# Key and value chunks of an encoder block: steps moved under them, and work moved from GpSimd to ScalarE, VectorE and TensorE

## The chip, the cores and the metric

The kernel runs on the 8 cores of one Trainium2 chip. Each core computes 64 of the 512 tokens and there is no exchange between cores. The metric is device time in microseconds of the slowest core. Engines are named as in the profile: PE is TensorE, DVE is VectorE, ACT is ScalarE, POOL is GpSimd, SP is SyncE, which here only issues transfers.

## The reference

The input x is 1 x 512 x 2048 in float32, all weights are float32. What is computed:

```
h  = RMSNorm(x);  z = h @ W_in + b_in        (2048 x 8192; columns: q 1024, k 512, v 512, conv u 1024, conv gate 1024, branch gates 4096)
A  = attention(rope(RMSNorm(q)), rope(RMSNorm(k)), v) @ W_attn_o     (8 query heads, 4 KV heads, 128 wide, over all 512 tokens)
C  = silu(LayerNorm(depthwise_conv31(u * sigmoid(ug)) + b)) @ W_conv_o
x  = x + (sigmoid(g_A) * A + sigmoid(g_C) * C) @ W_out
x  = x + (silu(dwconv3(h2 @ W_gate) + b) * (h2 @ W_val)) @ W_down,   h2 = RMSNorm(x)   (W_up 2048 x 11264, W_down 5632 x 2048)
y  = RMSNorm(x)
```

Rotation (rope) turns pairs of neighbouring elements of each head by angles from the token's row and column in a grid. The mean squares of all 512 tokens are needed for keys and values, those of the core's own tokens (64, with neighbours 66, with the convolution's reach 96) for the rest.

## The kernel before, in words

**Weights in chunks.** Every weight matrix is cut into chunks of 128 partitions x 2048 (1.049 MB). There are 228 of them in a fixed order: 64 of W_in (16 "glu" for the conv branch, 4 k, 8 q, 4 v, 32 gate), 8 + 8 of the two branch outputs (MIX), 16 of W_out (OUT), 132 of the feed forward in 11 rounds of 4 gate, 4 value and 4 down chunks. The order begins with 4 glu and one k, four times over, then 4 q and one v, twice, then the gate chunks with the last two v among them. So chunks 4, 9, 14, 19 are keys and 24, 29, 34, 39 values ("KV chunks").

**Three steps for each chunk.** Products are made to float32 accuracy out of rounded halves. ACT writes the rounded half w_high (L779, split, three buffers, so that chunk c+3 waits until PE has finished chunk c, semaphore chunk_used). DVE subtracts it from the raw chunk and writes w_low over it (L1071). PE multiplies (L1361 three: 12 matmuls for the core's own tokens; L1386 kv_chunk: 48 matmuls for all 512; L1373 two: 8 matmuls).

**The stream.** SP issues the transfers in order (L523 load). A chunk has a slot from plan_ring, and the transfer waits until the chunk that lay there before is used. There are 5 ring slots, two in the room of the gates (up to chunk 21), one in the room of the conv product, and later ones that come free when the keys' operands, values and attention buffers are done. x comes transposed (kv_x, four pieces of 1.049 MB) after the third glu chunk of each four.

**The order of everything else.** Each engine runs one list in order. Steps are put at numbers of chunks (GLU_DVE_AT, CONV_AT, K_DVE_AT, TURN_K_AT, Q_DVE_AT, SCORES_AT, ...): the step stands on its engine behind the split of that chunk, on PE behind its matmuls. An engine that waits there holds back its next split.

**Keys.** Just before the split of a k chunk ACT writes four kv_high (L802), just after it the squares of the same four pieces (L812); POOL adds the squares up (L624), each square waits for the sum before the last; DVE writes kv_low (L1090) behind the squares and ahead of its own split. After chunk 19 PE sums over partitions (L1498), POOL takes the root (L606), DVE evacuates the keys (L1189), ACT squares them (L894), DVE sums the squares, POOL takes the root, DVE scales (L1198, L1200), POOL rotates in 24 steps (L646 to L651), PE transposes (L1407 turn_k), ACT stores. Queries go the same way (L1206, L912, L1211, POOL L665 to L670, L1423).

**Conv branch, norm, mixing, feed forward.** The convolution over 31 taps is a product (L1156) and a reduction (L1160) on DVE for each of 8 tiles of channels, one of them behind each split from chunks 16 and 25 on. POOL adds the bias, and has the large steps of the layer norm (L693 to L702), the sum of the gated halves (L710 mix_m), and the three taps of the feed forward's convolution in six operations (L736 to L741); ACT's Silu (L1000) waits for these.

## Time and profile before

| | us |
|---|---|
| median of 3 runs | 862.54 (861.34 to 862.98) |
| the profiled execution, its own time | 861.97 |
| its span on the slowest core (3) | 860.2 |
| spans of the eight cores | 852.8 to 860.2 |
| busy PE, DVE, ACT, POOL | 719.9, 662.1, 524.8, 277.4 |
| moved by DMA | 249.50 MB, mean 290 GB/s |

The span runs from the first to the last instruction of the core. Busy time is the union of an engine's instructions. PE's matmuls overlap, so one lasts about 0.4 us while they start 0.22 us apart. An entry such as "[8.64 <-DVE w_low L1071]" is idle time of the engine just before the instruction, and what ended it.

### The profile page before, as it was taken

The page shows a single profiled execution, that of the slowest core. Times are in us where ns is not written, and L with a number is a line of the kernel's source. Part 1 is how long each engine was busy: PE and PEld are TensorE (multiplying, and loading weights), DVE is VectorE, ACT ScalarE, POOL GpSimd, SP SyncE. Part 2 cuts the span into 40 slices and gives each one's busy share as a digit, 9 for nine tenths or more (in the row PEclk, how much of TensorE's full clock was granted, in tenths as well). Part 3 has the DMA queues.
Part 4 walks back from the last instruction along what each step waited for, and adds up shares of the span by engine and source line. Part 5 has one row for each costly group of instructions (what it writes and reads, how often), then busy time and mean ns, then how long its engine had stood idle before and what let it go on. Part 6 is the DMA issues. An engine that isn't in the chain of part 4 may idle for free.

```text
span 860.2 us, 7966 instructions; the slowest of 8 cores (852.8 to 860.2 us)
## 1 busy us (share of the span) xinstructions
PE 719.9 (84%) x3062; PEld 477.5 (56%) x3062; DVE 662.1 (77%) x418; ACT 524.8 (61%) x465; POOL 277.4 (32%) x158
## 2 busy tenths in 40 slices
PE   3595785877999999999999899898797987878865
PEld 2374563654676566655565556564565655545543
DVE  4646469689864888889899779787887877778775
ACT  5533535223444767867688768567685676666665
POOL 2202102249960203013433552350523505043242
PEclk9787987989999999999999999998999999999997
DMA  8994736249689999999999999999999999999992
GB/s 250 322 338 159 224 103 210 72 125 287 210 261 306 318 327 295 310 337 344 347 336 334 344 339 346 336 344 341 346 334 341 342 346 335 344 341 343 338 275 50
DMA packets 37757, 249.50 MB, mean 290 GB/s; under 512 B 4465, under 2 KB 5299, under 8 KB 8371
## 3 DMA queue, kind: packets, MB, share of 16 engines
q1 hardware_dynamic: 36544, 245.12, 85.9%
q10 hardware_dynamic: 1175, 3.87, 1.6%
q8 instruction: 24, 0.39, 0.2%
q14 instruction: 14, 0.11, 0.0%
HBM read 248.45 MB, written 0.52 MB: 289 GB/s over the span
## 4 chain that ended last, share of the span: by engine, by line
PE 42%; POOL 15%; DVE 14%; DMA 10%; ACT 10%; issue 8%; SPq 1%; DVEq 0%; POOLq 0%; ACTq 0%
DVE w_low L1071 9%; PE bank L1368 9%; PE bank L1369 9%; PE bank L1370 9%; ACT w_high L779 6%; DMA w_raw<-w_up_dram 4%; DMA w_raw<-w_down_dram 4%; PE bank L1396 3%; PE bank L1397 3%; PE bank L1398 3%; POOL f_sum L738 2%; POOL f_sum L736 2%; DMA w_raw<-w_in_dram 2%; POOL f_tap L739 2%; PE bank L1382 2%
## 5 line engine op out<-in xcount | busy, mean ns | idle before, releaser
L1071 DVE TENSOR_TENSOR w_low<-w_raw,w_high 128x2048 fp32r<-128x2048 f32 x223 | 525.9, 2374 | 159.4 <-ACT w_high L779 158.0
L779 ACT ACTIVATE w_high<-w_raw 128x2048 fp32r<-128x2048 f32 x223 | 423.8, 1911 | 199.1 <-PE bank L1370 92.6
L1368 PE MATMUL bank<-w_high,loc_high 128*66 128x512 f32 (+1 forms) x224 | 92.5, 413 | 29.3 <-DVE w_low L1078 14.9
L736 POOL TENSOR_TENSOR f_sum<-f_near,par 128x256 f32<-128x256 f32 x11 | 27.8, 2526 | 238.1 <-ACT f_near L990 238.1
L1368 PE MATMUL bank<-w_high,h_high 128*66 128x512 f32 x176 | 75.6, 430 | 31.8 <-DVE w_low L1071 31.6
L1369 PE MATMUL bank<-w_low,loc_high 128*66 128x512 f32 (+1 forms) x224 | 91.1, 407 | 0.0
L1382 PE MATMUL bank<-w_high,u_pair 128*128 128x512 f32 x176 | 75.4, 428 | 18.7 <-DVE w_low L1071 18.0
L1370 PE MATMUL bank<-w_high,loc_low 128*66 128x512 f32 (+1 forms) x224 | 90.9, 406 | 0.0
L1396 PE MATMUL bank<-w_high,kv_high 128*128 128x512 f32 x128 | 56.4, 441 | 40.6 <-DVE w_low L1071 38.1
L1382 PE MATMUL bank<-w_high,h_pair 128*128 128x512 f32 x176 | 72.9, 414 | 10.9 <-DVE w_low L1071 10.6
L1369 PE MATMUL bank<-w_low,h_high 128*66 128x512 f32 x176 | 74.2, 422 | 0.0
L1370 PE MATMUL bank<-w_high,h_low 128*66 128x512 f32 x176 | 74.2, 421 | 0.0
L1383 PE MATMUL bank<-w_low,u_pair 128*128 128x512 f32 x176 | 70.5, 401 | 0.0
L1383 PE MATMUL bank<-w_low,h_pair 128*128 128x512 f32 x176 | 70.0, 398 | 0.0
L1368 PEld LDWEIGHTS bank<-w_high,loc_high 128*66 128x66 f32 (+1 forms) x224 | 33.5, 150 | 51.2 <-DVE w_low L1071 17.2
L1368 PEld LDWEIGHTS bank<-w_high,h_high 128*66 128x66 f32 x176 | 26.1, 148 | 56.8 <-DVE w_low L1071 28.7
L1382 PEld LDWEIGHTS bank<-w_high,u_pair 128*128 128x128 f32 x176 | 34.0, 193 | 41.7 <-DVE w_low L1071 22.2
L1396 PEld LDWEIGHTS bank<-w_high,kv_high 128*128 128x128 f32 x128 | 27.1, 212 | 49.3 <-DVE w_low L1071 40.2
L1397 PE MATMUL bank<-w_low,kv_high 128*128 128x512 f32 x128 | 54.4, 425 | 0.0
L1398 PE MATMUL bank<-w_high,kv_low 128*128 128x512 f32 x128 | 54.3, 424 | 0.0
L1382 PEld LDWEIGHTS bank<-w_high,h_pair 128*128 128x128 f32 x176 | 33.5, 190 | 26.7 <-DVE w_low L1071 15.8
L624 POOL TENSOR_TENSOR x_acc<-x_acc,x_sq 128x512 f32<-128x512 f32 x14 | 18.9, 1349 | 88.1 <-ACT x_sq L812 88.1
(190 smaller groups left out, 1044.6 us busy)
## 6 DMA issues: line engine op xcount, KB each, us to landing
w_raw<-w_up_dram SPq DMA_DIRECT2D x88, 1024.0 KB, 33.1
w_raw<-w_in_dram SPq DMA_DIRECT2D x63, 1024.0 KB, 11.9
w_raw<-w_down_dram SPq DMA_DIRECT2D x40, 1024.0 KB, 33.7
w_raw<-w_out_dram SPq DMA_DIRECT2D x16, 1024.0 KB, 19.0
w_raw<-w_attn_o_dram SPq DMA_DIRECT2D x8, 1024.0 KB, 6.6
...
```

What stands on the lines that cost most here:

```text
L624: pool.tensor_tensor(x_acc[:, :], first, x_sq[:, k % 2, :], ALU.add).then_inc(x_accumulated, 1)
L736: pool.tensor_tensor(f_sum[:, :, :], f_near[:, :, 1:1 + OWN], tap(1), ALU.mult)
L779: act.activation(high, w_raw[s][:, :], ACT.Copy).then_inc(high_split, 1)
L1071: dve.tensor_tensor(low[:, :], raw[:, :], high, ALU.subtract).then_inc(low_split, 1)
L1368: pe.matmul(ps, high[:, k0 + kk, :], wh, start=start, stop=False)
L1369: pe.matmul(ps, high[:, k0 + kk, :], wl, start=False, stop=False)
L1370: ins = pe.matmul(ps, low[:, k0 + kk, :], wh, start=False, stop=stop)
L1382: pe.matmul(ps, both, w_high[:, c % N_HIGH, part], start=first and kk == 0, stop=False)
L1383: ins = pe.matmul(ps, both, w_low[RING_SLOT[c]][:, part], start=False, stop=last and kk == KQ - 1)
L1396: pe.matmul(ps, kv_high[:, k, tok], wh, start=k == 0, stop=False)
L1397: pe.matmul(ps, kv_high[:, k, tok], wl, start=False, stop=False)
L1398: ins = pe.matmul(ps, kv_low[:, k, tok], wh, start=False, stop=k == KD - 1)
```

## The change

The order of the chunks stays. What is done and where changes so:

- **x.** Squares come from x with tokens on partitions: four new transfers x_tok of 1.049 MB (load_xtok, after chunks 4, 7, 14, 16), squared by ACT with a sum along the row (x_square at 6, 11, 16, 17). The second transfer waits for the rotation tables on POOL, whose inputs lie in its room. POOL's sums, and PE's sum over partitions, are gone. kv_high and kv_low stand behind the splits of chunks 2, 6, 11, 16 (KV_AT) and wait for no square; the transposed pieces are loaded behind chunk 1 and ahead of chunks 5, 10, 15.
- **Keys, queries.** ACT squares heads one by one with the sum as its second output, and scales the keys (k_squares, k_norms, q_squares). The gains are multiplied into the rotation tables by POOL at the start (rope_k, rope_q). DVE rotates: the keys in two halves of six operations on 512 elements a partition (rotate_k at 26), the queries in six (rotate_q behind the split of 32). turn_k stands at 26 and 28, in banks 4 and 5.
- **Conv.** Multiplications and reductions are put under the KV chunks: tiles at 16, 21, 26, 31, 36. ACT adds the bias, squares the deviations, and applies gain and bias of the norm in its Silu, by tile. DVE subtracts the mean and scales.
- **Attention.** Starts one chunk earlier; ACT multiplies the probabilities by the inverse sum. The values are stored at 42 and 43 in place of 41 and 42.
- **Mixing.** PE adds the two gated halves while it transposes them (turn_m); mix_m is gone.
- **Feed forward.** The taps are 12 operations of 64 columns on DVE in each round (ffn_taps, behind the split at offset 6 from the round's first value chunk).
- **Slots.** Seven ring slots in place of five and the two of the gates; the gates lie in two parts in the keys' operand room. Early slots are those of the conv product (to chunk 12) and of the attention buffers (to 26). The number of slots in the feed forward is 17, as before.

The diff, cut to its core:

```diff
-N_RING = 5
+N_RING = 7
...
-GLU_DVE_AT = (6, 11, 16, 20)
-GLU_PRODUCT_AT = (13, 21)
-GLU_SIGMOID_AT = (13, 21)
-TURN_C_AT = (13, 22)
-C_STORE_AT = (16, 25)
-CONV_AT = (16, 25)
-K_DVE_AT = 22
-TURN_K_AT = 31
-Q_DVE_AT = 30
-TURN_Q_AT = 36
-V_STORE_AT = 41
-
-SCORES_AT = 38
-MAX_AT = SCORES_AT + N_HIGH
+GLU_DVE_AT = (6, 11, 16, 21)
+GLU_SIGMOID_AT = (12, 22)
+GLU_PRODUCT_AT = (12, 22)
+TURN_C_AT = (12, 22)
+C_STORE_AT = (15, 25)
+CONV_AT = (16, 16, 21, 21, 21, 21, 26, 26, 31, 31, 31, 36, 36, 36, 36, 36)
+CONV_BIAS_AT = (28, 40)
+
+KV_AT = (2, 6, 11, 16)
+X_SQUARE_AT = (6, 11, 16, 17)
+X_LOAD_AFTER = (4, 7, 14, 16)
+X_MS_AT = 19
+K_EVACUATE_AT = 22
+K_SQUARE_AT = (23, 24)
+K_MS_AT = 25
+K_NORM_AT = 26
+K_ROPE_AT = 26
+TURN_K_AT = (26, 28)
+KT_STORE_AT = (29, 31)
+Q_DVE_AT = 31
+TURN_Q_AT = 31
+QT_STORE_AT = 34
+GATE_LOAD_AT = 28
+V_STORE_AT = 42
+
+SCORES_AT = 37
...
+            def load_xtok(t):
+                if t >= 2:
+                    sp.wait_ge(x_squared, t - 1)
+                if t == 1:
+                    sp.wait_ge(k_rope_gained, 4)
+                    sp.wait_ge(rope_gained, 4)
+                sp.dma_start(x_tok[t % 2][:, :], x_all[P * t:P * t + P, :]).then_inc(xtok_loaded[t], 16)
+
             for c, (kind, n, q) in enumerate(ORDER):
                 group = {"glu": GLU_GROUPS[n % DQ], "k": K_G, "v": V_G, "q": Q_G + n, "gate": GATE_G + n}[kind]
+                if kind == "glu" and n > 0 and q == 0:
+                    load_xt(n)
                 load(c, w_in[group, q])
-                if kind == "glu" and q == 2:
-                    load_xt(n)
+                if c == 1:
+                    load_xt(0)
+                if c in X_LOAD_AFTER:
+                    load_xtok(X_LOAD_AFTER.index(c))
...
+            def x_square(t):
+                act.wait_ge(xtok_loaded[t], 16)
+                if t == 0:
+                    act.wait_ge(loc_squared, KQ)
+                act.activation(x_tok[t % 2][:, :], x_tok[t % 2][:, :], ACT.Square,
+                               accum_out=x_ss[:, t:t + 1]).then_inc(x_squared, 1)
+
+            def k_squares(n):
+                act.wait_ge(k_evacuated, 2 * n + 2)
+                for t in range(2 * n, 2 * n + 2):
+                    for h in range(KV_HEADS):
+                        u = KV_HEADS * t + h
+                        act.activation(k_sq[:, u, :], k_tok[:, t, HD * h:HD * h + HD], ACT.Square,
+                                       accum_out=k_ss[:, u:u + 1]).then_inc(k_squared, 1)
+
+            def k_norms():
+                act.wait_ge(k_rstd_ready, 1)
+                for t in range(TT):
+                    for h in range(KV_HEADS):
+                        part = k_tok[:, t, HD * h:HD * h + HD]
+                        act.activation(part, part, ACT.Copy,
+                                       scale=k_rstd[:, KV_HEADS * t + h:KV_HEADS * t + h + 1]).then_inc(k_normed, 1)
+
+            def q_squares():
+                act.wait_ge(q_evacuated, 2)
+                act.wait_ge(chunk_used, ATT_FREE)
+                for h in range(HEADS):
+                    act.activation(q_sq[0:MIX, h, :], q_tok[0:MIX, HD * h:HD * h + HD], ACT.Square,
+                                   accum_out=q_ss[0:MIX, h:h + 1]).then_inc(q_squared, 1)
+
+            def conv_bias(b):
+                for tile in range(4 * b, 4 * b + 4):
+                    act.wait_ge(conv_summed, tile + 1)
+                    act.activation(conv[:, tile, :], conv[:, tile, :], ACT.Identity,
+                                   bias=col("conv_b", tile)).then_inc(conv_ready, 1)
+
+            def dev_square():
+                act.wait_ge(dev_ready, 1)
+                act.activation(conv_tap[:, :, :], conv[:, :, :], ACT.Square).then_inc(dev_squared, 1)
+
+            def normalise(h):
+                act.wait_ge(row_inv_ready, h + 1)
+                p = probs[0:MIX, h % 2, :]
+                act.activation(p, p, ACT.Copy, scale=row_inv[0:MIX, h:h + 1]).then_inc(probs_ready, 1)
...
-                dve.wait_ge(x_squared, k + 1)
...
+            def rotate(x0, x1, factors, temps):
+                a, b, d = temps
+                dve.tensor_tensor(a, x0, factors[0], ALU.mult)
+                dve.tensor_tensor(b, x1, factors[1], ALU.mult)
+                step(dve.tensor_tensor(d, x0, factors[2], ALU.mult))
+                dve.tensor_tensor(x0, a, b, ALU.subtract)
+                step(dve.tensor_tensor(x1, x1, factors[3], ALU.mult))
+                return dve.tensor_tensor(x1, x1, d, ALU.add)
+
+            def rotate_k(n):
+                ts = slice(2 * n, 2 * n + 2)
+                dve.wait_ge(k_rope_gained, 4)
+                dve.wait_ge(k_normed, TT * KV_HEADS)
+                if n > 0:
+                    dve.wait_ge(k_roped, n)
+                pairs = k_tok[:, ts, :].rearrange("p t (h j two) -> p t h j two", h=KV_HEADS, two=2)
+                factors = [rope_k[:, f, ts, :].unsqueeze(2).to_broadcast([P, 2, KV_HEADS, HALF]) for f in range(4)]
+                rotate(pairs[:, :, :, :, 0], pairs[:, :, :, :, 1], factors,
+                       [buf[:, :, :, :] for buf in k_rope]).then_inc(k_roped, 1)
...
                     glu_evacuate(GLU_DVE_AT.index(i))
+                if i in KV_AT:
+                    for k in range(KQ * KV_AT.index(i), KQ * KV_AT.index(i) + KQ):
+                        kv_low_of(k)
...
+            def ffn_taps(r):
+                dve.wait_ge(fnear_stored, 2 * r + 2)
+                if r > 0:
+                    dve.wait_ge(u_ready, r)
+                for k, before in ((1, 0), (0, 1), (2, 2)):
+                    for f in range(KQ):
+                        out, near = f_sum[:, f, :], f_near[:, f, k:k + OWN]
+                        w = col("ffn_w", FFN_K * (KQ * r + f) + k)
+                        if before == 0:
+                            ins = dve.tensor_scalar(out, near, w, col("ffn_b", KQ * r + f), ALU.mult, ALU.add)
+                        else:
+                            if f == 0:
+                                dve.wait_ge(f_tapped, 2 * KQ * r + KQ * before)
+                            ins = dve.scalar_tensor_tensor(out=out, in0=near, scalar=w, in1=out, op0=ALU.mult,
+                                                           op1=ALU.add)
+                        ins.then_inc(taps_ready if before == 2 else f_tapped, 1)
...
-                turns(n % 2, MIX, [mix_m[0:MIX, n % 2, P * k:P * k + P] for k in range(KQ)]).then_inc(m_turned, 1)
+                for k in range(KQ):
+                    out = bank[n % 2][:, MIX * k:MIX * k + MIX]
+                    for part in (mix_a, mix_c):
+                        ins = pe.matmul(out, part[0:MIX, n % 2, P * k:P * k + P], ident[0:MIX, 0:MIX],
+                                        start=part is mix_a, stop=part is mix_c)
+                ins.then_inc(m_turned, 1)
```

## Rows read from the trace of the kernel before

**Rows 1.** The page's slices: HBM rate in GB/s, 40 slices of 21.5 us.
```profile
GB/s 250 322 338 159 224 103 210 72 125 287 210 261 306 318 327 295 310 337 344 347 336 334 344 339 346 336 344 341 346 334 341 342 346 335 344 341 343 338 275 50
```

**Rows 2.** Stretches: length, busy us of each engine (instructions), granted clock, DMA share, GB/s.
```profile
43.00:275.00 232.00, 187.54 (x763) 135.28 (x764) 166.00 (x89) 89.42 (x78) 87.46 (x51) 0.89 0.66 207
275.00:358.00 83.00, 81.94 (x421) 51.33 (x420) 68.20 (x69) 63.36 (x70) 12.19 (x6) 1.00 0.95 311
358.00:400.00 42.00, 41.94 (x188) 24.68 (x187) 38.71 (x25) 30.88 (x20) 8.75 (x2) 1.00 1.00 334
400.00:800.00 400.00, 348.40 (x1461) 225.99 (x1460) 326.50 (x181) 279.85 (x220) 142.73 (x71) 0.96 1.00 341
```

**Rows 3.** Waits of SyncE's queue: us in total, times, longest.
```profile
SPq L545 <- PE bank L1398: 140.6, 8, 23.4
```

**Rows 4.** ScalarE in order of time: start, length, instruction, idle before; splits c+3 of KV chunks.
```profile
56.37 1.92 ACT L779 ACTIVATE w_high<-w_raw 128x2048 fp32r<-128x2048 f32 x1 [13.59 <-PE bank L1398]
...
90.05 1.92 ACT L779 ACTIVATE w_high<-w_raw 128x2048 fp32r<-128x2048 f32 x1 [14.56 <-PE bank L1398]
...
124.97 1.92 ACT L779 ACTIVATE w_high<-w_raw 128x2048 fp32r<-128x2048 f32 x1 [13.17 <-PE bank L1398]
...
159.07 1.91 ACT L779 ACTIVATE w_high<-w_raw 128x2048 fp32r<-128x2048 f32 x1 [7.64 <-PE bank L1398]
...
193.90 1.92 ACT L779 ACTIVATE w_high<-w_raw 128x2048 fp32r<-128x2048 f32 x1 [13.14 <-PE bank L1398]
...
224.06 1.92 ACT L779 ACTIVATE w_high<-w_raw 128x2048 fp32r<-128x2048 f32 x1 [1.01 <-PE bank L1398]
...
251.38 1.92 ACT L779 ACTIVATE w_high<-w_raw 128x2048 fp32r<-128x2048 f32 x1 [9.12 <-PE bank L1398]
...
275.11 1.27 ACT L869 ACTIVATE v_tok<-bank,x_rstd 128x512 f32<-128x512 f32 x2 [9.77 <-PE bank L1398]
```

**Rows 5.** Order of time, ScalarE and TensorE, ahead of chunk 9.
```profile
71.26 0.63 ACT L812 ACTIVATE x_sq<-kv_x 128x512 f32<-128x512 f32 x1 [1.37 <-POOL x_acc L624]
...
76.05 0.79 PE L1396 MATMUL bank<-w_high,kv_high 128*128 128x512 f32 x1 [8.64 <-DVE w_low L1071]
```

**Rows 6.** Stretches at the start of chunk 9 and behind it.
```profile
76.00:81.50 5.50, 5.45 (x13) 4.29 (x14) 5.06 (x3) 0.00 (x0) 0.00 (x0) 0.50 0.01 3
...
82.00:89.00 7.00, 7.00 (x32) 5.75 (x32) 0.00 (x0) 0.00 (x0) 0.00 (x0) 1.00 0.01 2
```

**Rows 7.** Order of time of SyncE's queue, when chunks 75 to 78 are issued.
```profile
358.69 2.77 SPq L545 DMA_DIRECT2D w_raw<-w_conv_o_dram  x3
```

**Rows 8.** Groups of VectorE by line and shape: busy us, mean ns, idle before.
```profile
L1071 DVE TENSOR_TENSOR w_low<-w_raw,w_high 128x2048 fp32r<-128x2048 f32 x223 | 525.9, 2374 | 159.4 <-ACT w_high L779 158.0
...
L1090 DVE SCALAR_TENSOR_TENSOR kv_low<-kv_x,par,kv_high 128x512 fp32r<-128x512 f32 x16 | 27.5, 1722 | 11.4 <-ACT x_sq L812 11.4
...
L1156 DVE TENSOR_TENSOR conv_prod<-c_near,par 128x2046 f32<-128x2046 f32 x8 | 20.6, 2571 | 0.0
...
L1160 DVE TENSOR_REDUCE conv<-conv_prod 128x66 f32<-128x2046 f32 x8 | 18.2, 2273 | 0.0
...
L1252 DVE TENSOR_TENSOR mix_a<-bank,gates 66x512 f32<-66x512 f32 x4 | 2.7, 680 | 0.0
...
L1286 DVE SCALAR_TENSOR_TENSOR h_low<-bank,par,h_high 128x66 fp32r<-128x66 f32 x16 | 3.4, 274 | 0.0
```

**Rows 9.** Groups of ScalarE and GpSimd by line and shape.
```profile
L858 ACT ACTIVATE o_high<-bank,par 128x66 fp32r<-128x66 f32 x8 | 2.4, 297 | 0.0
...
L646 POOL TENSOR_TENSOR k_rope<-k_tok,rope_cs 128x256 f32<-128x256 f32 x4 | 8.8, 2204 | 5.0 <-DVE k_tok L1200 4.7
...
L649 POOL TENSOR_TENSOR k_tok<-k_rope,k_rope 128x256 f32<-128x256 f32 x4 | 3.0, 741 | 0.3
...
L606 POOL TENSOR_TENSOR k_rstd<-k_ms,neg_half 128x16 f32<-128x16 f32 x1 | 4.9, 4876 | 12.6 <-DVE k_ms L1095 12.6
```

**Rows 10.** Order of time of ScalarE in the last round, its wait for the taps.
```profile
832.75 0.42 ACT L1000 ACTIVATE f_sum<-f_sum 128x256 f32<-128x256 f32 x1 [4.72 <-POOL f_sum L741]
```

More of the change, by code:

```diff
@@ L219 @@
 PROD_FREE = max(c for c in range(MIX_C) if RING_SLOT[c] == PROD_SLOT) + 1
+ATT_FREE = max(c for c in range(MIX_C) if RING_SLOT[c] == ATT_SLOT) + 1
 assert RING_SLOT[FIN_C] not in RING_SLOT[FIN_C + 1:]
@@ L302, in build @@
         m_low = at("m_low", [KD, MIX], F32R, r_loc + KD * MIX * 4)
-        x_sq = at("x_sq", [2, SEQ], F32, r_k)
-        x_acc = at("x_acc", [SEQ], F32, r_k + 2 * SEQ * 4)
+        x_tok = [at(f"x_tok{b}", [D], F32, (r_k, r_kt)[b]) for b in range(2)]
         k_tok = at("k_tok", [TT, ATTN_KV], F32, r_k)
@@ L416, in build @@
         loc_summed = sem("loc_summed")
+        xtok_loaded = [sem(f"xtok_loaded{t}") for t in range(TT)]
         x_squared = sem("x_squared")
[L418 to L419 removed]
         meansq_ready = sem("meansq_ready")
@@ L872, in c_silu @@
                 act.wait_ge(c_normed, 1)
-                act.activation(conv[:, :, :], conv[:, :, :], ACT.Silu).then_inc(c_swished, 1)
-                act.wait_ge(c_swished, 1)
+                for tile in range(KC):
+                    act.activation(conv[:, tile, :], conv[:, tile, :], ACT.Silu, bias=col("ln_b", tile),
+                                   scale=col("ln_g", tile)).then_inc(c_swished, 1)
+                act.wait_ge(c_swished, KC)
                 act.activation(c_high[:, :, 0:OWN + 1], conv[:, :, 1:MIX], ACT.Copy).then_inc(c_high_ready, 1)
@@ L879, in _ @@
             act.wait_ge(gain_loaded, 16)
-            for i, (kind, n, q) in enumerate(ORDER):
-                if kind == "k":
-                    kv_highs(q)
+            for i in range(MIX_C):
                 split(i)
@@ new lines, in q_evacuate, with rotate_q @@
+            def q_evacuate(n):
+                dve.scalar_tensor_tensor(out=q_tok[0:MIX, block_cols(n)], in0=bank[6 + n][0:MIX, :],
+                                         scalar=x_rstd[0:MIX, TT:TT + 1], in1=b_qk[0:MIX, block_cols(n)],
+                                         op0=ALU.mult, op1=ALU.add).then_inc(q_evacuated, 1)
+            def rotate_q():
+                dve.wait_ge(rope_gained, 4)
+                dve.wait_ge(q_squared, HEADS)
+                pairs = q_tok[0:MIX, :].rearrange("p (h j two) -> p h j two", h=HEADS, two=2)
+                factors = [rope_q[0:MIX, f, :].unsqueeze(1).to_broadcast([MIX, HEADS, HALF]) for f in range(4)]
+                rotate(pairs[:, :, :, 0], pairs[:, :, :, 1], factors,
+                       [buf[0:MIX, :, :] for buf in q_rope]).then_inc(q_roped, 1)
@@ L1168, in _ @@
+            for i in range(MIX_C):
                 split(i)
```

366 lines of the change are left out of this document (144 added, 222 removed).

## The prediction

> **What bounds the kernel now.** I read the page's slices first, then the stretches, the waits of the load queue, and last ScalarE's order of time. The slices of HBM rate fall into two halves: from slice 13 on the core draws about 340 GB/s, before that it swings between 72 and 338 [rows 1]. The stretches say the same with the engines beside it: from 400 to 800 us DMA is busy all the time at 341 GB/s while TensorE has 52 us idle, from 43 to 275 us it moves only 207 GB/s [rows 2]. So the end is set by the weight stream, and the time lost is where the stream stood still: 232 x (1 - 207/341) = 91 us. The stream stood still because its slots were not free. Its queue waited 140.6 us for the last matmul of the eight key and value chunks alone [rows 3]. So the pace of those chunks sets the stream before 275 us.
>
> ScalarE's splits mark that pace, for the split of chunk c+3 waits for TensorE to finish c. The eight marks [rows 4] put the ends of the K and V chunks 4, 9, 14, 19, 24, 29, 34, 39 at 56.4, 90.1, 125.0, 159.1, 193.9, 224.1, 251.4 and 275.1 us. A warm matmul takes 7.0/32 = 0.22 us [rows 6]; with small gaps 0.225, so a plain chunk of 12 is 2.7, a K or V chunk of 48 is 10.8, and a block of four plain and one K chunk 21.6. The blocks take 34 to 35 us each up to chunk 24. What fills them is seen in [rows 5]: ahead of each K chunk ScalarE's squares wait for GpSimd's sums (1.37 idle and 0.63 of work, a pitch of 2.0, four times), VectorE's kv_low waits for the squares, TensorE stands 8.6 us, and its first 5.5 us after that run at a granted clock of 0.50, the 1.2 GHz level, before it is at 1.00 again, 2.4 GHz [rows 6].
>
> After chunk 39 TensorE is busy 81.9 of 83 us [rows 2]; nothing there but its own work counts.
>
> From which point does the stream carry the end? The queue issues chunks 76 to 78 in one go when 75 has got the slot of chunk 62, at 358.7 [rows 7]; from there DMA runs at 334 and then 341 GB/s without a break [rows 2]. Everything later is 1.049 MB a chunk at 341, 3.08 us, and compute has to keep that pace only. So the time after is the time before, less what chunk 62 is used earlier, less what the tail gives.
>
> **Part 1, squares from token-major x, kv_high and kv_low two chunks ahead of their K chunk.** The 15 sums on GpSimd, 16 squares and their waits go. Four squares of 128x2048 come, 1.92 each as w_high [rows 4], at chunks 6, 11, 16, 17. The four kv_low (1.72 each [rows 8]) stay, but stand under the K chunk before. How much fits there: TensorE is fed for 10.8 + 2 x 2.7 = 16.2 us, VectorE owes three splits of 2.29, so 9.3 us of other work costs nothing. Four token-major transfers are new, 4.2 MB, 12.3 us at 341. The first two land before chunk 9, where nothing hides them.
>
> I build the marks again. Chunk 4: the chain of squares is gone, 8 us, so 48 instead of 56.4. Chunk 9: by then the stream must bring 10 chunks, two pieces of transposed x, two of token-major x (14.7 MB) and about 2.2 MB of local x, tables and biases. It moves 12.3 MB in two slices [rows 1]; the other 4.6, with some lag, at 338 take 15 us, landing at 58; split on ScalarE and VectorE 1.9 + 2.3, 10.8 of matmuls: 73.5. The load of token-major x 1 also holds SyncE's queue until GpSimd has made both rotation tables (eight small operations, up to 2.2 each by the rotation's mean [rows 9] after the first root at about 26, so to 39 or 44); eight chunks are issued ahead of it and land until about 45, so I cost it nothing; without that cover up to 5 us.
> Chunk 14: 21.6, so 95. Chunk 19: at chunk 16 VectorE has four kv_low, a glu evacuation (0.74) and a conv pair (2.3 + 2.3), 12.2 against 9.3, so 2.9 late; 0.9 for transposes: 120.5.
>
> **Part 2, keys.** At 21 two conv pairs and one evacuation are 9.9 (0.6 late); at 22 and 23 the four evacuations of the keys and the glu product delay the split of 23 by about 2, transposes 0.8; chunk 24 ends at 146 (about 25.4). The key chain then: sums of squares by 16 small operations on ScalarE (0.3 to 0.4 each, from 0.297 for 128x66 [rows 9]), the root 4.9 on GpSimd [rows 9], 16 scalings (4.4), then 12 rotation steps of 512 elements on VectorE at 0.68 (from mix_a [rows 8], the nearest 512-element product), 8.2. Chunk 24 begins at 135; k_ms is out at 140.4, the root at 145.5, the scalings at 149.5, the rotation at 157.8. TensorE is through chunk 26 at 152 and stands 5.7 for the transposes, 1 for the next split, 2.6 of transposes, and about 2 at the lower clock (half of a restart as in [rows 6]). Chunk 29 ends at 146 + 21.6 + 11.3 = 179. Below, the chain could be wholly hidden (0); above, if a strided, broadcast product is twice mix_a, 8 more.
>
> **Part 3, queries.** Conv work (6.8) and the evacuations (1.4) stand ahead; eight squares 2.6, the split of 32 on both engines 4.2, six rotation steps 4.1 follow, done 24.3 after chunk 29 began, where TensorE has work for 16.2 and stands 7.9 with transposes 1 and 2 of slow clock: chunk 34 at 179 + 21.6 + 10.9 = 211.5. Bounds 0 and 4 more. Chunk 39: 21.6, scores 0.9, at chunk 36 five conv halves and a gate 12.1 against 9.3: 2.8; 237 against 275.1, 38 earlier.
>
> **Part 4, attention and layer norm.** Scaling of probabilities on ScalarE, subtraction and scaling of the norm on VectorE, Silu with gain and bias in eight pieces. TensorE's own work is unchanged, and it has no idle time to give but 1.1 us; the values' evacuations no longer stand ahead of a split, 1.5. Chunk 62 is used 39.5 earlier, at about 319. Can the stream follow? It must have brought some 92 MB by then, 288 GB/s of 341: yes. Ring depth stays 17 in the last stage, one to three more before chunk 33.
>
> **Part 5, taps of the gated feed forward.** GpSimd's six steps go, twelve small ones come on VectorE in each of 11 rounds. Nearest row: 0.274 for 128x66 [rows 8]; below 0.15, above 0.68. At 0.2 to 0.27 it is 3 us a round, beside 12 splits of 2.29 and 0.8: 31.5 of the 36.9 us in which the stream brings 12 chunks. Cost 0. In the last round alone nothing is behind it: ScalarE waits 4.72 for GpSimd's sum [rows 10]; I take 2 back (0 to 4).
> The merging of gated halves by TensorE instead of GpSimd lies where the stream leads: 0.
>
> *A rule weighed.* One shape of rotation step, 128x256, takes 2.2 us in the mean on one line of GpSimd and 0.74 on another [rows 9]. The Trainium skill, SBUF — State Buffer, Who interferes with whom, says that a VectorE instruction with two SBUF inputs and a GpSimd one that reads SBUF exclude each other, whichever starts second. The trace agrees. By it VectorE would also be quicker once GpSimd is silent, conv products 2.57 to 2.29, 2 us over eight; without it nothing. The sum leaves it out.
>
> **Sum.** 861.97 (span 860.2) - 38 - 1.5 - 2 = 820.5; the median of the runs before is 0.6 higher. I say 820.
>
> **Rivals.**
> *Stalls hidden* (0.15): the waits at chunks 16, 22, 27, 32, 36 (2.9, 2.1, 0.6, 8.7, 9.9, 2.8, together 27) don't come up. 793. For: VectorE is under its budget in most blocks. Against: the root of 4.9 can't shrink.
> *Dearer rotations or squares* (0.20): 18 steps at 1.36 instead of 0.68, 12 more: 832; with the held queue's 5, 837.
> *Transfers in the way* (0.05): all four token-major loads exposed (6 more) and both chains at their upper end (12), and 7 from chunks 9 to 19 starving: 845.
> *Slower* (0.05): the taps make VectorE the bound of the feed forward. It has 36.9 - 28.3 = 8.6 us free a round, 0.72 per step; the whole gain is gone at 0.72 + 41.5/132 = 1.03 us a step; at 1.5 it is 103 us more, 923. For: two steps of a kind wait on each other. Against: no VectorE operation of that size is above 0.3.
>
> **How the numbers follow.** Forecast 0.55 (own range 811 to 829). Range 800 to 839: leaves out most of the first rival, the last two. Faster 0.94, within 0.2% (what a measurement can tell from no change) 0.01, slower 0.05.
>
> **What would show it.** Right: no x_acc on GpSimd, the marks of [rows 4] near 48, 74, 95, 121, 146, 179, 212, 237; the first 43 us full, 43 to 235 us above 260 GB/s; the chunks 76 to 78 issued at about 319; the stretch of steady 341 as long as before; a wait of TensorE of 5 to 8 us at the key and the query transposes. Wrong: the steady stretch below 341 GB/s or ScalarE waiting for taps in each round (part 5); a stream under 330 GB/s near 50 us (part 1); marks that lag from chunk 24 on (parts 2, 3).

## The result, and the profile after

The changed kernel takes 825.6 us (median of four runs, 823.96 to 838.76) against 862.76 for the kernel before beside it (861.34 to 905.74): ratio 0.9568, 95% interval 0.9542 to 0.9595, 37 us less. The forecast was 820, its range 800 to 839. The profiled execution took 826.28 us with a span of 824.5, so the forecast's own sum, 820.5, missed it by 5.8. In some runs the cores of one die were granted a lower clock and took some per cent longer; ratios leave such runs out.

The page of the kernel after, the totals and the HBM rate (40 slices of 20.6 us):

```profile
span 824.5 us, 8123 instructions; the slowest of 8 cores (815.3 to 824.5 us)
...
PE 712.1 (86%) x3102; PEld 474.9 (58%) x3102; DVE 655.7 (80%) x558; ACT 545.8 (66%) x543; POOL 40.1 (5%) x40
...
GB/s 262 280 342 335 344 344 242 166 128 291 203 284 313 342 305 272 326 346 341 347 322 343 346 344 335 335 343 347 345 321 344 349 346 324 344 343 348 327 299 90
```

Where [rows 1] fell to 159 from the fourth slice on, the stream now runs at 335 to 344 from 41 to 124 us. It is still held from 124 to 185 us, around the key transposes (163.7), and again at 206 to 227 us, behind the query transposes (195.6). The stretches, cut at the ends of chunks 9, 14, 19, 24, 29, 34 and 39 (start and end, length, busy us of TensorE, its weight loads, VectorE, ScalarE and GpSimd, granted clock, DMA share, GB/s):

```profile
47.00:76.00 29.00, 24.20 (x97) 17.53 (x97) 21.72 (x16) 20.07 (x18) 0.00 (x0) 0.94 0.99 330
76.00:98.50 22.50, 22.50 (x103) 17.15 (x101) 12.95 (x9) 14.44 (x16) 0.00 (x0) 1.00 0.98 342
98.50:127.00 28.50, 24.28 (x97) 17.88 (x96) 25.03 (x17) 13.13 (x9) 1.02 (x1) 0.88 0.91 321
127.00:152.50 25.50, 23.13 (x102) 15.90 (x101) 22.73 (x15) 16.88 (x49) 4.94 (x1) 1.00 0.60 206
152.50:184.00 31.50, 25.74 (x113) 18.23 (x112) 25.99 (x21) 15.37 (x24) 0.00 (x0) 0.89 0.54 168
184.00:215.50 31.50, 25.77 (x106) 17.69 (x105) 22.48 (x17) 12.48 (x23) 5.81 (x1) 0.84 0.69 234
215.50:241.00 25.50, 23.15 (x100) 15.83 (x99) 18.52 (x14) 12.70 (x12) 0.00 (x0) 1.00 0.86 289
241.00:325.00 84.00, 81.66 (x420) 51.36 (x419) 63.26 (x62) 69.22 (x83) 0.55 (x1) 1.00 0.89 302
...
400.00:765.00 365.00, 316.32 (x1338) 208.96 (x1337) 319.34 (x287) 265.78 (x211) 14.74 (x9) 0.98 1.00 340
```

The second stretch shows what part 1 was to bring: DMA full at 342 GB/s and TensorE without an idle moment, where [rows 2] had 207 GB/s. Most of the time that is still lost lies in the four rows with a clock below 1.00, in which TensorE is busy 24.2 of 29.0, 24.3 of 28.5, 25.7 of 31.5 and 25.8 of 31.5 us. The last row answers to the steady one of [rows 2]: 340 GB/s against 341, with VectorE at 319 of 365 us.

The marks of [rows 4] answer as ScalarE's waits for TensorE, at chunks 9, 19, 34 and 39, and SyncE's queue issues chunks 76 to 78 at 325.83, where [rows 7] had 358.69:

```profile
76.40 1.92 ACT L713 ACTIVATE w_high<-w_raw 128x2048 fp32r<-128x2048 f32 x1 [0.91 <-PE bank L1427]
...
127.48 1.92 ACT L713 ACTIVATE w_high<-w_raw 128x2048 fp32r<-128x2048 f32 x1 [8.99 <-PE bank L1427]
...
215.79 1.92 ACT L713 ACTIVATE w_high<-w_raw 128x2048 fp32r<-128x2048 f32 x1 [8.97 <-PE bank L1427]
...
241.18 1.92 ACT L713 ACTIVATE w_high<-w_raw 128x2048 fp32r<-128x2048 f32 x1 [6.79 <-PE bank L1427]
...
325.83 2.72 SPq L560 DMA_DIRECT2D w_raw<-w_conv_o_dram  x4
```

Ends of chunks in us on core 3, the slowest in both profiles, from the last matmul of each chunk; a block is the time since the mark ahead of it:

| chunk | before | forecast | after | block, forecast | block, after |
|---|---|---|---|---|---|
| 4 | 56.1 | 48 | 47.1 | | |
| 9 | 89.8 | 73.5 | 76.1 | 25.5 | 29.0 |
| 14 | 124.7 | 95 | 98.5 | 21.5 | 22.4 |
| 19 | 158.8 | 120.5 | 127.2 | 25.5 | 28.7 |
| 24 | 193.6 | 146 | 152.5 | 25.5 | 25.3 |
| 29 | 223.8 | 179 | 184.2 | 33 | 31.7 |
| 34 | 251.1 | 211.5 | 215.5 | 32.5 | 31.3 |
| 39 | 274.9 | 237 | 240.9 | 25.5 | 25.4 |
| 62 | 358.1 | 319 | 325.3 | 82 | 84.4 |
| end of span | 860.2 | | 824.5 | | 499.2 (before 502.1) |

### The profile page after: what moved, and what is told of

Same layout as the page of the kernel before. It is cut to its first block, busy times and chain, and to the rows that moved or that the text cites. A ratio compares the mean times of both kernels' runs of the same rounds, so it can differ in the third digit from the quotient of the medians.

```text
span 824.5 us, 8123 instructions; the slowest of 8 cores (815.3 to 824.5 us)
## 1 busy us (share of the span) xinstructions
PE 712.1 (86%) x3102; PEld 474.9 (58%) x3102; DVE 655.7 (80%) x558; ACT 545.8 (66%) x543; POOL 40.1 (5%) x40
## 4 chain that ended last, share of the span: by engine, by line
PE 37%; DMA 34%; DVE 16%; ACT 8%; issue 3%; SPq 1%; POOL 1%; DVEq 0%; POOLq 0%; ACTq 0%
DMA w_raw<-w_down_dram 16%; PE bank L1397 10%; PE bank L1398 9%; PE bank L1399 9%; DVE w_low L1049 9%; DMA w_raw<-w_up_dram 8%; DMA w_raw<-w_in_dram 8%; ACT w_high L713 5%; DVE conv_prod L1131 2%; PE bank L1411 2%; DMA g_fin<-g_final_dram 2%; DVE conv L1135 2%; PE bank L1412 2%; PE bank L1569 1%; PE bank L1462 1%
## 5 line engine op out<-in xcount | busy, mean ns | idle before, releaser
L1049 DVE TENSOR_TENSOR w_low<-w_raw,w_high 128x2048 fp32r<-128x2048 f32 x223 | 507.1, 2290 | 141.9 <-ACT w_high L713 140.9
L1397 PE MATMUL bank<-w_high,loc_high 128*66 128x512 f32 (+1 forms) x224 | 96.2, 429 | 32.1 <-DVE w_low L1049 17.8
L1411 PE MATMUL bank<-w_high,h_pair 128*128 128x512 f32 x176 | 72.3, 411 | 18.3 <-DVE w_low L1049 18.2
L1397 PE MATMUL bank<-w_high,h_high 128*66 128x512 f32 x176 | 71.3, 405 | 0.7 <-DVE w_low L1049 0.5
L1399 PE MATMUL bank<-w_high,h_low 128*66 128x512 f32 x176 | 70.4, 400 | 0.0
L1425 PE MATMUL bank<-w_high,kv_high 128*128 128x512 f32 x128 | 50.1, 392 | 0.1
L1427 PE MATMUL bank<-w_high,kv_low 128*128 128x512 f32 x128 | 49.9, 390 | 0.0
L1426 PE MATMUL bank<-w_low,kv_high 128*128 128x512 f32 x128 | 49.8, 389 | 0.0
L1399 PEld LDWEIGHTS bank<-w_high,loc_low 128*66 128x66 f32 (+1 forms) x224 | 34.4, 153 | 21.4 <-issue 1.4
L1398 PEld LDWEIGHTS bank<-w_low,loc_high 128*66 128x66 f32 (+1 forms) x224 | 34.6, 155 | 19.2 <-issue 2.2
L1412 PEld LDWEIGHTS bank<-w_low,u_pair 128*128 128x128 f32 x176 | 34.9, 199 | 5.9
## 6 DMA issues: line engine op xcount, KB each, us to landing
kv_x<-xt_all_dram SPq DMA_DIRECT2D x4, 1024.0 KB, 25.8
x_tok<-x_all_dram SPq DMA_DIRECT2D x4, 1024.0 KB, 24.2
```

The source lines that it names most:

```text
L1049: dve.tensor_tensor(low[:, :], raw[:, :], high, ALU.subtract).then_inc(low_split, 1)
L1397: pe.matmul(ps, high[:, k0 + kk, :], wh, start=start, stop=False)
L1398: pe.matmul(ps, high[:, k0 + kk, :], wl, start=False, stop=False)
L1399: ins = pe.matmul(ps, low[:, k0 + kk, :], wh, start=False, stop=stop)
L1411: pe.matmul(ps, both, w_high[:, c % N_HIGH, part], start=first and kk == 0, stop=False)
L1412: ins = pe.matmul(ps, both, w_low[RING_SLOT[c]][:, part], start=False, stop=last and kk == KQ - 1)
```

## Experiments

Each ran on the eight cores, beside runs of the kernel before on the same chip: experiments 1 to 4 on one chip, 5 to 8 on a second, 9 and 10 on a third, the last two runs on a fourth. The chips differ: the kernel before had medians from 863.01 to 871.85. So ratios are compared within a chip, and marks are given as the median over die 0's four cores (after: 47.2, 74.8, 97.2, 125.3, 151.2, 183.0, 213.3, 240.0 and, for chunk 62, 324.4; end of span 821.7).

**1. What were the squares worth?** The kernel before, with 14 of the 16 squares and sums left out.

```diff
                 for k in range(KQ * n, KQ * n + KQ):
+                    if k >= 2:
+                        continue
...
-            for k in range(1, KD):
+            for k in range(1, 2):
```

> The kernel before, with 14 of the 16 squares of transposed x and 14 of the 15 sums on GpSimd left out (the mean squares of all tokens come from two pieces only). Nothing else is moved. Theory 1 (the end is the time at which chunk 62 is used, plus a constant, and the four waits of VectorE for ScalarE's squares ahead of a K chunk are the largest part of what is lost before it): each of the four waits is 6 to 8 us with 2.5 us of slow clock behind it, the first has two squares left, so chunk 62 is used 28 us earlier and the time is 835, between 828 and 842. Theory 2 (the gain of the change comes mostly from the key and query chains behind chunk 19 and from GpSimd's silence): at most 10 us less, 853 or more.

Measured: 841.51 us (841.03 to 841.87) against 869.73, ratio 0.9674 (0.9649 to 0.9699), 28 us less. ScalarE's marks at chunks 9, 14 and 19:

```profile
79.35 1.92 ACT L779 ACTIVATE w_high<-w_raw 128x2048 fp32r<-128x2048 f32 x1 [10.18 <-PE bank L1400]
...
103.91 1.92 ACT L779 ACTIVATE w_high<-w_raw 128x2048 fp32r<-128x2048 f32 x1 [9.35 <-PE bank L1400]
...
133.56 1.91 ACT L779 ACTIVATE w_high<-w_raw 128x2048 fp32r<-128x2048 f32 x1 [8.26 <-PE bank L1400]
```

Against [rows 4] that is 10.7, 21.1 and 25.5 us earlier, and behind chunk 19 the distance stays: the squares and their sums cost about 10 us in each of the blocks that end at chunks 9 and 14, and 4 in the next. Chunk 4 ends only 1 us earlier, for two squares of the first piece stay. In these 10 us are also about 3.6 of kv_low, which is quicker without the sums on GpSimd (four of 0.81 us instead of 1.72, below). All this is the largest part of the change, 25 to 28 of its 37 us. The new slots, and kv_high ahead of its chunk, were not tried alone.

**2. The taps back on GpSimd.** The changed kernel with the six GpSimd steps a round of the kernel before.

```diff
+            for r in range(ROUNDS):
+                ...
+                step(pool.tensor_tensor(f_tap[:, :, :], f_near[:, :, 0:OWN], tap(0), ALU.mult))
+                ...
-                for run, offset, last_offset in ((ffn_taps, 6, 5), (u_product, 9, 6), (u_lows, 10, 7)):
+                for run, offset, last_offset in ((u_product, 9, 6), (u_lows, 10, 7)):
```

> The changed kernel with the taps of the feed forward back on GpSimd, in six operations as before. Theory 1 (the weight stream hides the 11 rounds but for the last one): 2 us more than the changed kernel, 0 to 4, so 827.6. Theory 2 (ScalarE's wait for GpSimd's sum costs its 3 to 5 us in every round, and the taps are a main part of the gain): 20 to 40 us more, 846 to 866.

Measured: 835.52 us (833.74 to 836.03), ratio 0.9604 (0.9581 to 0.9627). ScalarE's wait in the last round, first with the taps on GpSimd (core 1), then in the changed kernel:

```profile
806.82 0.42 ACT L997 ACTIVATE f_sum<-f_sum 128x256 f32<-128x256 f32 x1 [4.64 <-POOL f_sum L695]
```

```profile
794.74 0.42 ACT L978 ACTIVATE f_sum<-f_sum 128x256 f32<-128x256 f32 x1 [0.82 <-DVE f_sum L1328]
```

That is 3.8 us more, and [rows 10] had 4.72. From chunk 62 to the end it takes 504.8 us on die 0, the next two kernels on that chip 503.0 and 500.6, which makes 2 to 4 us for the taps on VectorE; on die 1 it takes 502.4 and experiment 4 has 502.9, which makes nothing. So they bring 0 to 4 us at the end, and not the 20 to 40 of the second theory. The two ratios (0.9604 and 0.9568) differ by 3 us, but their intervals overlap and they come from two chips.

**3. The key rotation left out.** The changed kernel without its twelve rotation steps on the keys.

```diff
-                if i == K_ROPE_AT:
-                    rotate_k(0)
-                    rotate_k(1)
...
-                pe.wait_ge(k_roped, 2)
+                pe.wait_ge(k_normed, TT * KV_HEADS)
```

> The changed kernel with the keys not rotated (the 12 VectorE operations of rotate_k left out; the transposes wait for the scalings). Theory 1 (what VectorE is late with behind chunk 26 stands one to one in the end): rotation is 8.0 us on VectorE ahead of the split of chunk 27, of which TensorE waits for about 6, with a part of the slow clock behind it: 6 to 8 us less than the changed kernel, 818.5. Theory 2 (later slack takes it up, in the query chain or in the stream): 0 to 2 us less.

Measured: 832.02 us (824.2 to 838.97), ratio 0.9537 (0.9467 to 0.9607), too wide to decide; the marks do. On die 0 chunk 29 ends at 178.6, in experiment 2 on the same chip at 185.9: 7.3 us, and 7.4 at chunk 62. The chain to the key transposes is exposed with its last 7 us, as part 2 had it.

**4. One token-major transfer of four.** The four squares all read the first one. With the second transfer, the wait of SyncE's queue for GpSimd's tables goes too.

```diff
-                if c in X_LOAD_AFTER:
+                if c == X_LOAD_AFTER[0]:
```

> The changed kernel with three of the four token-major transfers left out (the squares are taken four times from the first one, so that ScalarE's work stays; the mean squares are wrong). 3.1 MB less in the stream, and SyncE's queue no longer waits for GpSimd's tables. Theory 1 (only what lands late for TensorE counts: chunk 9 was 3 us later than worked out, and chunks 15 and 16 held VectorE up so that chunk 17 was 4.7 us late): 4 to 8 us less than the changed kernel, 819.5. Theory 2 (every byte in the stream counts): 9.2 us less, 816.5. Theory 3 (the ring is ahead anyway): no difference.

Measured: 829.18 us (825.08 to 835.18), ratio 0.954 (0.9489 to 0.9591). The block from chunk 14 to 19 takes 22.0 us instead of 29.0 in experiment 2, TensorE has no wait in it, and chunk 62 ends 7.7 us earlier. Chunk 9 does not end earlier (77.1 against 77.2). So the transfers, and the wait for the tables, cost nothing ahead of chunk 9, and the transfers 7 us behind chunk 14, where the forecast had them hidden. How that goes shows in the changed kernel, in ScalarE, then VectorE, then TensorE, then SyncE's queue:

```profile
90.79 1.92 ACT L713 ACTIVATE w_high<-w_raw 128x2048 fp32r<-128x2048 f32 x1 [6.90 <-DMA w_raw<-w_in_dram]
...
94.11 1.92 ACT L713 ACTIVATE w_high<-w_raw 128x2048 fp32r<-128x2048 f32 x1 [0.70 <-DMA w_raw<-w_in_dram]
...
96.07 2.29 DVE L1049 TENSOR_TENSOR w_low<-w_raw,w_high 128x2048 fp32r<-128x2048 f32 x1 [1.03 <-ACT w_high L713]
98.28 0.74 DVE L1081 SCALAR_TENSOR_TENSOR glu<-bank,x_rstd,glu 96x512 f32<-96x512 f32 x1
98.94 2.73 DVE L1067 SCALAR_TENSOR_TENSOR kv_low<-kv_x,par,kv_high 128x512 fp32r<-128x512 f32 x4
101.59 2.28 DVE L1131 TENSOR_TENSOR conv_prod<-c_near,par 128x2046 f32<-128x2046 f32 x1
103.90 2.28 DVE L1135 TENSOR_REDUCE conv<-conv_prod 128x66 f32<-128x2046 f32 x1
106.10 6.68 DVE L1049 TENSOR_TENSOR w_low<-w_raw,w_high 128x2048 fp32r<-128x2048 f32 x3
...
108.44 0.74 PE L1397 MATMUL bank<-w_high,loc_high 128*96 128x512 f32 x1 [4.22 <-DVE w_low L1049]
...
75.52 0.33 SPq L572 DMA_DIRECT2D x_tok<-x_all_dram  x1
76.34 40.50 SPq L560 DMA_DIRECT2D w_raw<-w_in_dram  x10
```

Chunks 15 and 16 land at 90.8 and 94.1. The low part of 16 ends at 98.3, and only then come the side work of chunk 16 (98.3 to 106.1) and the low part of 17, and TensorE, which is through chunk 16 at 104, stands 4.22 us and then runs part of the block at the lower clock (0.88 over the stretch). A block between two KV chunks takes TensorE 21.6 us; five chunks, a piece of transposed x and one of token-major x, as the queue brings them from chunk 12 to chunk 16, are 7 transfers of 3.08 at 341 GB/s, also 21.6 us. So the stream had no slack there to make good what it owed since the start.

**5. The changed kernel again, on the chip of experiments 6 to 8.**

> The changed kernel unchanged, beside the other runs of this chip, for a comparison on one chip. On an earlier chip its ratio to the kernel before was 0.9568. Every theory expects 0.955 to 0.959; chunk 62 used at 322 to 327 us.

Measured: 832.83 us (831.34 to 837.38), before 863.01, ratio 0.967 (0.9625 to 0.9716), above the 0.955 to 0.959 that was expected. The marks on die 0 are those of the first profile within 1 us; cores 4 and 5 had a clock of 0.93 and their die ended 4.5 us later.

**6. Queries ahead of the conv work.** The query evacuations ahead of the conv pair at chunk 31, their rotation there too, conv work moved to chunks 36 and 41.

```diff
-CONV_AT = (16, 16, 21, 21, 21, 21, 26, 26, 31, 31, 31, 36, 36, 36, 36, 36)
+CONV_AT = (16, 16, 21, 21, 21, 21, 26, 26, 31, 31, 36, 36, 36, 36, 41, 41)
...
+                if i == Q_DVE_AT:
+                    dve.wait_ge(chunk_used, end_of("q", 1))
+                    for n in range(2):
+                        q_evacuate(n)
```

> The changed kernel with the query chain re-ordered: behind the split of 31 VectorE evacuates the queries first, then one conv pair, then rotates; the conv halves moved away from there stand at 36 and 41, the bias of the second four tiles at 42. Theory 1 (TensorE's wait of 8 us for the query transposes, its 2 us of slow clock and the 3 us at chunk 37 are all VectorE's order, and a microsecond at chunk 62 is one at the end): 9 us less than the changed kernel, 6 to 12. Theory 2 (chunks are pulled forward but from chunk 62 on the weight stream, which nothing here speeds up, sets the end, so part of it is given back in the last stage): chunk 62 9 us earlier, the end 3 to 6 us.

Measured: 829.23 us (815.76 to 831.33). Only one run, the profiled one with 815.76, was granted 0.97 on all cores, so there is no ratio. Profile, die 0: chunk 39 ends at 228.9 against 240.4 in experiment 5, and the span is 13 us shorter. ScalarE's marks at chunks 29, 34 and 39 (core 7):

```profile
186.52 1.92 ACT L713 ACTIVATE w_high<-w_raw 128x2048 fp32r<-128x2048 f32 x1 [3.73 <-PE bank L1427]
...
209.02 1.92 ACT L713 ACTIVATE w_high<-w_raw 128x2048 fp32r<-128x2048 f32 x1 [8.97 <-PE bank L1427]
...
232.08 1.91 ACT L713 ACTIVATE w_high<-w_raw 128x2048 fp32r<-128x2048 f32 x1 [6.79 <-PE bank L1427]
```

The two blocks are 22.5 and 23.1 us, where the changed kernel has 30.3 and 26.7 (die 0), and TensorE has no wait left at the query transposes: the query chain is then hidden.

**7. Three of the token-major transfers and two squares later.**

```diff
-X_SQUARE_AT = (6, 11, 16, 17)
-X_LOAD_AFTER = (4, 7, 14, 16)
-X_MS_AT = 19
+X_SQUARE_AT = (6, 11, 18, 20)
+X_LOAD_AFTER = (4, 9, 16, 18)
+X_MS_AT = 21
```

> The changed kernel with three of its token-major transfers later in the stream (after chunks 9, 16 and 18 in place of 7, 14 and 16), squares at 18 and 20, mean squares at 21. The same bytes as before. Theory 1 (chunk 9 waits for its landing, and the split of 17 is late by 4.7 us because pieces of x stand ahead of chunks 15 and 16): chunk 19 is used 5 to 7 us earlier, as in the run that left three transfers out, and the time is 3 to 6 us less than the changed kernel. Theory 2 (only fewer bytes help): no difference.

Measured: 832.79 us (832.07 to 835.38), ratio 0.9668 (0.9638 to 0.9699), no different from experiment 5, where 3 to 6 us less were expected. Chunk 19 ends at 121.2 instead of 126.3 on die 0, but chunk 24 at 149.7 instead of 151.6, and 2.2 us are left at chunk 62. TensorE (core 1) at chunks 17, 22 and 23:

```profile
103.01 0.47 PE L1397 MATMUL bank<-w_high,loc_high 128*96 128x512 f32 x1 [0.24 <-DVE w_low L1049]
127.25 0.45 PE L1397 MATMUL bank<-w_high,loc_high 128*66 128x512 f32 x1 [2.03 <-DVE w_low L1049]
133.15 0.69 PE L1397 MATMUL bank<-w_high,loc_high 128*66 128x512 f32 x1 [2.55 <-DVE w_low L1049]
```

The wait of 4.2 us is all but gone here (1.7 and 2.6 us are left of it on cores 0 and 2), and the next block has two waits where the changed kernel had one (2.21): the side work at chunk 21, two conv pairs and the mean, now meets a TensorE that is 5 us earlier.

**8. Both, and each half of the key rotation as soon as its own scalings are done.**

```diff
-dve.wait_ge(k_normed, TT * KV_HEADS)
+dve.wait_ge(k_normed, TT * KV_HEADS // 2 * (n + 1))
```

> Both re-orderings in one, and the second half of the keys' rotation no longer holds the first: rotation of each half starts when its own eight scalings are done. If the waits are separate, their gains add: 9 and 5 and 2.5, so chunk 62 some 16 us earlier than in the changed kernel, and by theory 1 the time 13 to 17 us less, about 811 on the chip of the first comparison. By theory 2 (given back in the stream) 6 to 10 us less.

Measured: 810.67 us (810.46 to 835.87), ratio 0.9405 (0.9383 to 0.9426); on die 0 chunk 62 ends 15.5 us earlier than in experiment 5, the span 16.0. TensorE's wait at the key transposes went from 5.53 to 2.02 us on core 7, and to between 0.1 and 3.2 on cores 0, 2, 3 and 4.

**9. Four of the eight Silu pieces one chunk earlier**, on top of 8.

```diff
+                if i == SILU_AT - 1:
+                    c_silu_half()
```

> The last kernel (all three re-orderings) with the eight small Silu operations of the conv branch in two halves, behind the splits of chunks 57 and 58. Theory 1 (in the changed kernel eight of 0.35 in place of one of 0.65 hold the split of 59 back by 2.1 us, and TensorE waits for it; all of that stands in the end): the stretch from chunk 39 to chunk 62, 84.3 us before this, is 82 to 83, and the time 1.5 to 2.5 us less. Theory 2 (that stretch is longer for another reason, the scaling of probabilities on ScalarE): no difference.

Measured: 818.14 us (817.24 to 820.07) against 871.85, ratio 0.9402 (0.9372 to 0.9432). All cores had a clock of 0.88 to 0.90, so it can't be compared with 8 by its marks; the ratio is the same, and the 1.5 to 2.5 us that were expected are not shown.

**10. Keys ahead of the conv work too**, on top of 9: the means of the keys at chunk 24, no conv pair at 26.

```diff
-K_MS_AT = 25
+K_MS_AT = 24
...
-CONV_AT = (16, 16, 21, 21, 21, 21, 26, 26, 31, 31, 36, 36, 36, 36, 41, 41)
+CONV_AT = (16, 16, 21, 21, 21, 21, 31, 31, 36, 36, 36, 36, 41, 41, 41, 41)
```

> That kernel with the key chain first as well: the mean squares of the keys behind the split of 24 in place of 25, and the conv pair that stood ahead of the key rotation moved to 31, those of 31 and later to 36 and 41. Theory 1: the block from chunk 24 to 29, 28.5 us in the last kernel, becomes 24 to 26, the block to 39 1 us longer, the end 2 to 4 us less than e9. Rival (the conv work now stands against the queries, and what is won at 27 is lost at 32 and 42): within 1 us of e9.

Measured: 813.54 us (812.03 to 827.14) against 871.85, ratio 0.9336 (0.9305 to 0.9366), 4.6 us less than experiment 9 on the same chip. Its profile fell on cores at a clock of 0.85 to 0.92. So it ran again, with the changed kernel beside it, on another chip:

> The changed kernel again, beside the last version on one chip, for the price of the re-orderings without the difference between chips. Every theory: ratio to the kernel before 0.955 to 0.967, chunk 62 used at 322 to 330 us.

> The last version again. Theory 1 (separate waits that add: 9 at the queries, 5 at token-major x, 2 to 5 at the keys, 2 at Silu): 17 to 21 us less than the changed kernel on the same chip, ratio to the kernel before 0.933 to 0.943, chunk 62 used at 304 to 308 us where TensorE is granted its full clock, and the stretch from chunk 62 to the end as long as in the changed kernel. Rival (the weight stream holds the end, only the marks move): 10 us or less.

Measured: the changed kernel 834.93 us (832.87 to 837.3), ratio 0.9644 (0.959 to 0.9698), with chunk 62 at 334.6, later than expected (see the last section); the version of 10 820.0 (802.59 to 831.85; the two runs granted 0.97 or more on all cores took 802.59 and 802.91), ratio 0.9274 (0.9201 to 0.9347). Its stretches cut at chunks 24, 29, 34, 39 and 62 (core 5), where the changed kernel had 31.7, 31.3, 25.4 and 84.4 us:

```profile
150.00:174.00 24.00, 24.00 (x116) 17.43 (x114) 22.27 (x18) 13.99 (x26) 0.00 (x0) 1.00 0.69 221
174.00:197.00 23.00, 23.00 (x108) 16.38 (x107) 20.55 (x14) 11.48 (x12) 3.61 (x1) 1.00 0.90 296
197.00:220.00 23.00, 22.97 (x99) 15.54 (x97) 21.76 (x14) 11.67 (x9) 0.00 (x0) 1.00 0.99 331
220.00:302.00 82.00, 80.62 (x417) 50.91 (x416) 65.63 (x64) 69.28 (x87) 0.55 (x1) 1.00 0.91 312
```

TensorE has no idle time under either rotation and its clock stays at 1.00 in all four stretches. Chunk 62 ends at 302.4 on die 0, 22.0 earlier than in the first profile of the changed kernel, and the span, 798.6, is 23.1 shorter, a little more than the 17 to 21 expected. This version beats both kernels.

## Why the prediction was right, and where its steps missed

**From chunk 62 to the end: right, and the frame of it all.** That a microsecond at chunk 62 is one at the end holds from the kernel before, 499.3 us on its die 0, to the nine profiles of the changed kernel and of the variants that do all of the work with the taps on VectorE: 494.6 to 498.6 (die 0; in the first profile of version 10 die 1), while chunk 62 moved from 357.6 to 302.4. The stream stayed at 339 to 341 GB/s between 400 and 750 us. It holds within a chip: on that of experiments 1 to 4 the stream had 336 to 337 in all four profiles, and the same stretch took 500.6 to 505.9.

**Part 1, right in its size, wrong in two places.** The squares went, and chunk 4 came at 47.1 for 48. Chunk 9 came 2.6 late: the second slice brought 280 GB/s, where the sum took [rows 1] for it (322), so chunk 9 landed at 60.8 and not at 58. The queue was held where the forecast had it (the second token-major transfer went out at 42.0, on core 1 at 38.9), but that is not what lowered the rate. Cores 1 and 3 of the same profile from 21 to 43 us:

```profile
21.00:43.00 22.00, 19.46 (x83) 14.34 (x83) 9.57 (x8) 8.56 (x8) 4.53 (x9) 0.92 1.02 332
21.00:43.00 22.00, 18.92 (x73) 13.59 (x73) 9.68 (x8) 8.19 (x7) 4.52 (x9) 0.84 0.97 283
```

Of each pair of cores (0 and 1, 2 and 3, and so on) one has 332 to 353 GB/s there and the other 271 to 289, and experiment 4, without the held queue, is split in the same way. Chunk 9 ends at 72.3 to 73.7 on the four quicker cores, where 73.5 was forecast, and at 74.9 to 76.1 on the others. The kernel before has the same split, and its core 3, from which the sum took its rate, is on the quick side (323 against 287 on core 2). So the step that missed here is to take one core's rate for the slowest core's. The second miss is the block to chunk 19, 28.7 for 25.5. The term "2.9 late at chunk 16" came from kv_low at 1.72 us and a budget of 9.3; kv_low took 0.74, the work was 7.8, under the budget. What cost 7 us was a term set to nothing, the token-major transfers (experiment 4 leaves out one ahead of chunk 9 and two behind chunk 14). The rival *transfers in the way* had it, "7 from chunks 9 to 19 starving", with a chance of 0.05; its other terms did not come. So two misses of opposite sign left 3.2 us, and that it was no more is luck.

**Parts 2 and 3, right in the mechanism.** TensorE stands at the two transposes, as the changed kernel's rows show:

```profile
163.71 1.97 PE L1433 MATMUL bank<-ident,k_tok 128*128 128x128 f32 x8 [5.53 <-DVE k_tok L1153]
...
195.59 1.14 PE L1433 MATMUL bank<-ident,q_tok 66*128 66x66 f32 x8 [5.73 <-DVE q_tok L1153]
```

For the keys 5.7 was forecast. The steps behind it: the root 4.94 (4.9), the scalings 4.80 (4.4), a rotation step 0.68 to 0.69 (0.68, from mix_a of [rows 8]), so the rival *dearer rotations* fell. The block is 1.3 shorter since the slow stretch behind the wait cost about 1 us and not 2. For the queries the wait is 5.73, 7.9 was forecast; the slow stretch is 13 matmuls at a pace of 0.43 where 0.225 is usual, 2.7 us instead of 2. That the stalls are real and not hidden is shown by experiments 3, 6 and 10: taken away, each gives its time back at chunk 62 and at the end. The rival *stalls hidden* fell for this change, and was then built: that rival had 793, the version of 10 takes 802.6 at its best.

**Part 4, the step that missed most for its size.** The stretch from 39 to 62 was to be 1.5 shorter than before and is 84.4, 1.2 longer; 2.7 of the 5.8 us. The sum took 1.5 out of a stretch in which it had itself counted 1.1 of idle time, and Silu in eight pieces was not given a place in the queue of splits. ScalarE, and VectorE behind it:

```profile
302.68 1.28 ACT L844 ACT_TABLE_LOAD   x1
303.97 2.78 ACT L844 ACTIVATE conv<-conv,par 128x66 f32<-128x66 f32 x8
...
307.44 1.90 ACT L713 ACTIVATE w_high<-w_raw 128x2048 fp32r<-128x2048 f32 x1
...
309.37 2.29 DVE L1049 TENSOR_TENSOR w_low<-w_raw,w_high 128x2048 fp32r<-128x2048 f32 x1 [3.73 <-ACT w_high L713]
```

From 302.68 to 307.44 no split is made; the kernel before has one Silu of 0.65 us in place of the 2.78. Splitting the eight (10, at full clock) brought the stretch to 83.2 on die 0 against 84.4, and that run had other conv steps in the stretch too, so this cause is likely and not shown alone. At 83.2 the stretch is as long as in the kernel before, so no run shows the 1.5 us for the values either.

**Part 5, right.** Twelve steps a round of 281 and 308 ns, a little above the 200 to 270 of the forecast, stay beside the splits; no split waits for them, and the *slower* rival fell. In the last round 3.9 us came back (4.72 to 0.82) for 2; all in all the tail is 2.9 shorter on core 3 and 2.0 by the medians of die 0, for 2.

Together, on core 3: chunks 4 to 19 +6.7, chunks 24 to 39 -2.8, the stretch to 62 +2.7, the tail -0.9, which is the 5.8 of the miss but for rounding. That the blocks from chunk 19 to 39 and the tail came out 3.7 shorter than their sums, and so made up for part of it, is luck too.

**The rule weighed.** VectorE's groups in the changed kernel:

```profile
L1049 DVE TENSOR_TENSOR w_low<-w_raw,w_high 128x2048 fp32r<-128x2048 f32 x223 | 507.1, 2290 | 141.9 <-ACT w_high L713 140.9
L1328 DVE SCALAR_TENSOR_TENSOR f_sum<-f_near,par,f_sum 128x64 f32<-128x64 f32 x88 | 19.2, 281 | 0.8
L1131 DVE TENSOR_TENSOR conv_prod<-c_near,par 128x2046 f32<-128x2046 f32 x8 | 18.3, 2290 | 0.1
L1135 DVE TENSOR_REDUCE conv<-conv_prod 128x66 f32<-128x2046 f32 x8 | 18.3, 2283 | 0.2
...
L1067 DVE SCALAR_TENSOR_TENSOR kv_low<-kv_x,par,kv_high 128x512 fp32r<-128x512 f32 x16 | 10.9, 741 | 0.0
```

Against [rows 8]: conv_prod 2571 to 2290, w_low 2374 to 2290, kv_low 1722 to 741, and the reduction, which reads one tile, 2273 to 2283. With GpSimd at 40 us instead of 277, each of these steps with two SBUF inputs became quicker and the one with a single input did not. Two runs show the cause. In the kernel before without its sums on GpSimd (experiment 1) kv_low falls and conv_prod, beside other GpSimd work, stays (2573 ns); with only the taps back (experiment 2) w_low rises again, and conv_prod, beside which GpSimd stays silent, does not (2289):

```profile
L1092 DVE SCALAR_TENSOR_TENSOR kv_low<-kv_x,par,kv_high 128x512 fp32r<-128x512 f32 x16 | 12.0, 809 | 2.6 <-ACT x_sq L813 2.6
```

```profile
L1068 DVE TENSOR_TENSOR w_low<-w_raw,w_high 128x2048 fp32r<-128x2048 f32 x223 | 516.5, 2331 | 173.7 <-ACT w_high L732 172.3
```

This is the rule of the Trainium skill, SBUF — State Buffer, Who interferes with whom, and these rows agree with it. The prediction applied it to the conv products, 2 us, and there it fits to 0.01 us an instruction; it should have gone over every VectorE group with two SBUF inputs beside GpSimd, and kv_low, 16 x 0.98 = 16 us of VectorE's time, was the large one.
